# Weight units loaded in pairs into a deeper ring, and a new order at the mixer's end

**Profiler page.** One profiled execution on the slowest core, in us unless ns is written; L12 is line 12 of the kernel. 1 busy time (PEld: TensorE's weight loads), 2 busy tenths in 40 slices (PEclk: granted clock), 3 DMA queues, 4 the chain that ended last, 5 costly groups with the idle time before them and its releaser, 6 DMA issues.

```text
span 1358.2 us, 21429 instructions
## 1 busy us (share of the span) xinstructions
PE 1317.6 (97%) x6926; PEld 1095.6 (81%) x6926; DVE 1063.9 (78%) x1281; ACT 974.1 (72%) x1377; POOL 91.9 (7%) x73
## 2 busy tenths in 40 slices
PE   7999999999999999999999999999999999999998
PEld 6998678888798977788888888778887788887886
DVE  5775765555477657898999988898988899988996
ACT  6678574444466886688877887787887788787784
POOL 0145100000001740000000000000000000000000
PEclk9999999999999999899999999999999999999999
DMA  9412265555252115599999999899999899998995
GB/s 331 139 63 79 80 216 187 187 186 184 85 184 91 63 48 170 204 357 336 338 366 381 337 356 349 294 368 369 336 356 336 305 378 353 352 356 320 360 372 196
DMA packets 97134, 351.92 MB, mean 259 GB/s; under 512 B 10928, under 2 KB 11712, under 8 KB 96896
## 3 DMA queue, kind: packets, MB, share of 16 engines
q1 hardware_dynamic: 96080, 348.23, 71.1%
q0 software_dynamic: 368, 1.57, 0.3%
q10 hardware_dynamic: 576, 0.70, 0.2%
HBM read 348.62 MB, written 1.84 MB: 258 GB/s over the span
## 4 chain that ended last, share of the span: by engine, by line
PE 85%; DVE 6%; ACT 3%; issue 3%; DMA 2%; POOL 0%; DVEq 0%; ACTq 0%; SPq 0%; POOLq 0%
PE bank L969 72%; DVE wlo L412 3%; PE bank L1322 2%; PE bank L1128 1%; PE bank L1387 1%; PE bank L1116 1%; DMA arena<-in_wst 1%; PE bank L1139 1%; ACT whi L407 1%; DMA raw<-in_wst 1%; PE bank L1408 1%; PE bank L1083 1%; PE bank L1397 0%; DMA vec<-in_vecs 0%; PE bank L1482 0%
## 5 line engine op out<-in xcount | busy, mean ns | idle before, releaser
L412 DVE TENSOR_TENSOR wlo<-raw,whi 128x1024 fp32r<-128x1024 f32 x460 | 556.4, 1231 | 76.9 <-ACT whi L407 72.6
L407 ACT ACTIVATE whi<-raw 128x1024 fp32r<-128x1024 f32 x460 | 482.2, 1056 | 113.7 <-PE bank L969 59.9
L969 PE MATMUL bank<-whi,xhi 128*128 128x512 f32 (+2 forms) x1016 | 403.8, 397 | 6.7 <-DVE wlo L412 5.3
L969 PE MATMUL bank<-whi,xlo 128*128 128x512 f32 (+2 forms) x1016 | 391.7, 386 | 0.0
L969 PE MATMUL bank<-wlo,xhi 128*128 128x512 f32 (+2 forms) x1016 | 389.8, 384 | 0.0
L412 DVE TENSOR_TENSOR wlo<-arena,whi 128x1024 fp32r<-128x1024 f32 x198 | 241.3, 1222 | 57.0 <-ACT whi L407 54.0
L407 ACT ACTIVATE whi<-arena 128x1024 fp32r<-128x1024 f32 x198 | 209.2, 1061 | 56.7 <-PE bank L969 44.1
L969 PEld LDWEIGHTS bank<-whi,xhi 128*128 128x128 f32 x1016 | 191.2, 188 | 44.3 <-issue 10.2
L969 PEld LDWEIGHTS bank<-whi,xlo 128*128 128x128 f32 x1016 | 191.1, 188 | 39.4
L969 PEld LDWEIGHTS bank<-wlo,xhi 128*128 128x128 f32 x1016 | 191.7, 189 | 36.7 <-issue 2.2
L969 PE MATMUL bank<-whi,hthi 128*128 128x512 f32 x432 | 171.9, 398 | 1.7 <-DVE htlo L1799 1.6
(11 more groups left out here) (288 smaller groups left out, 1235.8 us busy)
## 6 DMA issues: line engine op xcount, KB each, us to landing
raw<-in_wst SPq DMA_DIRECT2D x458, 512.0 KB, 5.3
arena<-in_wst SPq DMA_DIRECT2D x198, 512.0 KB, 5.2
con<-in_cons SPq DMA_DIRECT2D x1, 1414.0 KB, 11.0
h<-in_x SPq DMA_DIRECT2D x2, 512.0 KB, 4.5
lor<-in_lora SPq DMA_DIRECT2D x1, 768.0 KB, 12.4
ext_dram<-arena POOLq DMA_DIRECT2D x1, 768.0 KB, 7.4
bias<-ext_dram POOLq DMA_DIRECT2D x1, 512.0 KB, 5.8
out_h<-h SPq DMA_DIRECT2D x2, 256.0 KB, 2.6
```

What stands on the lines that cost most here:

```text
L407: e.activation(whi[:, n % HELD, used(n)], landing(n)[:, used(n)], ACT.Copy).then_inc(sem("w_high"), 1)
L412: e.tensor_tensor(wlo[:, n % HELD, used(n)], landing(n)[:, used(n)], whi[:, n % HELD, used(n)].bitcast(F32), ALU.subtract).then_inc(sem("w ...
L969: ins = mm(out_, a, b, start=start and n == 0, stop=stop_ and n == 2, skip_group_check=True)
```

**Starting point.**

- time, median of 3 runs: 1356.29 us (1354.78 to 1357.71)
- profiled execution, its own time: 1359.96 us
- its span: 1358.2 us
- TensorE products busy: 1317.6 us (97%)
- TensorE weight loads busy: 1095.6 us (81%)
- VectorE busy: 1063.9 us (78%)
- ScalarE busy: 974.1 us (72%)
- chain that ended last: TensorE 85%, VectorE 6%, ScalarE 3%, issue 3%, DMA 2%
- weight loads: 656 of 512 KB, 5.2 to 5.3 us from issue to landing (median)
- HBM read: 348.62 MB

**Reference program.**

```python
def reference(x, ...):
    h = x
    for layer in range(DEPTH):
        xn = _rms_norm(h, mix_norm_g[layer])
        za, zb, zc, zd = _split(xn @ w_in[layer], SEGMENTS)
        ya = _mixer_dilated(za, ...)
        yb = _mixer_conv(zb, ...)      # GLU, causal depthwise conv, layer norm per 64 channels, silu
        yc = _mixer_rwkv7(zc, ...)
        yd = _mixer_gla(zd, ...)
        h = h + jnp.concatenate([ya, yb, yc, yd], axis=-1) @ w_out[layer]
        hn = _rms_norm(h, ffn_norm_g[layer])
        h = h + (_swiglu(hn, wg, wu, wd) if layer == 0 else _moe(hn, router, wg, wu, wd))
    return h

def _swiglu(x, wg, wu, wd):
    return (jax.nn.silu(x @ wg) * (x @ wu)) @ wd
```

**Change tried.** Two units, adjacent on the host, are loaded by one DMA of 1 MB. `lay_out` stores the pairs so that each of the 128 rows has 8 KB in one piece. The ring stays at 6 slots in the dense part and has 12 in the experts; the 8 slots beyond `raw` lie at the arena's end, and slots 6 and up are first loaded once the feed-forward part's rows begin (`h_part`). The mixers' units are still loaded singly. At the mixer's end the mean and the variance product of mixer B are issued earlier on TensorE, the low parts of units 28 to 31 and of the attention rows change places with B's steps on VectorE, and ScalarE takes the attention rows' high part after B's logarithm, exponential and table load. Some semaphores are merged.

```diff
-RING = 6
+RING = {0: 6, 1: 12}
+EARLY = 6
...
+        def slots(n, count):
+
+            L = 0 if n < LAYER1_AT else 1
+            s = (n - (DENSE_AT, MOE_AT)[L]) % RING[L]
+            if s < RAW:
+                return raw[:, s:s + count, :].rearrange("p a c -> p (a c)")
+            o = arena.shape[1] - (s // 2 - 1) * 2 * UC + s % 2 * UC
+            return arena[:, o:o + count * UC]
...
+        def landed(n):
+
+            if n < LAYER1_AT:
+                m = (n - DENSE_AT) // 2
+                return m % 3, 16 * (m // 3 + 1)
+            m = (n - MOE_AT) // 2
+            return m % 6, 16 * (m // 6 + 1) + (16 * (F_UNITS // 6) if m % 6 < 3 else 0)
+
         def hi(e, n, reg=None):
 
-            e.wait_ge(sem(f"raw_in{n % RING}"), at(reg, 16 * F_UNITS // RING, 16 * (n // RING + 1)))
+            if n < DENSE_AT or LAYER1_AT <= n < MOE_AT:
+                m = n if n < DENSE_AT else n - F_UNITS
+                e.wait_ge(sem(f"raw_in{m % RAW}"), 16 * (m // RAW + 1))
+            else:
+                k, v = landed(n)
+                e.wait_ge(sem(f"pair_in{k}"), at(reg, 16 * F_UNITS // RING[1], v))
...
             def first_ring(first, layer):
-                for i in range(RING):
+                for i in range(0, RING[layer], 2):
+                    n = first + i
                     if i == RAW:
                         sp.wait_ge(sem("C_oc"), layer + 1)
-                    load(first + i, RAW if i < RAW else RING, first + i)
+                    if i == EARLY:
+                        sp.wait_ge(sem("h_part"), 6 * layer + 1)
+                    if i < RAW:
+                        sp.wait_ge(sem("w_split"), n + 2 - RAW)
+                    sp.dma_start(slots(n, 2), wst[n // 2]).then_inc(sem(f"pair_in{landed(n)[0]}"), 16)
+
+            def stream(first, count, source, depth):
+                assert count % depth == 0 and first % 2 == 0 and source % 2 == 0
+
+                with sp.Fori(0, count // depth) as r:
+                    for i in range(0, depth, 2):
+                        n = first + i
+                        sp.wait_ge(sem("w_split"), r * depth + (n + 2 - depth))
+                        sp.dma_start(slots(n, 2), wst[bass.ds(r * (depth // 2) + (source + i) // 2, 1)]
+                                     .rearrange("a p c -> p (a c)")).then_inc(sem(f"pair_in{landed(n)[0]}"), 16)
...
@@ ScalarE, mixer's end @@
                 hi(e, unit(L, 31))
-                y_high(L, 2, "A_pv")
 
                 e.wait_ge(sem("B_var"), L + 1)
-                act(sqB, two(2), ACT.Ln, bias=C("eps", 2, 3)).then_inc(sem("B_ln"), 1)
-                e.wait_ge(sem("B_ln"), L + 1)
+                act(sqB, two(2), ACT.Ln, bias=C("eps", 2, 3)).then_inc(sem("B_rs"), 1)
+                e.wait_ge(sem("B_rs"), 2 * L + 1)
                 act(sqB, sqB, ACT.Exp, scale=-0.5).then_inc(sem("B_rs"), 1)
                 tables(SET_SILU)
+                y_high(L, 2, "A_pv")
                 e.wait_ge(sem("B_norm"), L + 1)
...
@@ TensorE, mixer's end @@
                 turn_p(0, 0)
+                e.wait_ge(sem("B_add"), (CW + 1) * (L + 1))
+                e.wait_ge(sem("C_ln"), L + 1)
+                mm(bank[2][:, :], blk, acc, start=True, stop=True).then_inc(sem("B_mean"), 1)
                 e.wait_ge(sem("A_p"), T * (L + 1))
                 turn_p(1, 6)
                 turn_p(2, 7)
                 project(L, 1)
+                e.wait_ge(sem("B_xc"), L + 1)
+                mm(bank[2][:, :], blk, sqB, start=True, stop=True).then_inc(sem("B_var"), 1)
                 e.wait_ge(sem("A_pt"), 3 * (L + 1))
...
                 ins.then_inc(sem("A_pv"), 1)
-                e.wait_ge(sem("B_add"), (CW + 1) * (L + 1))
-                e.wait_ge(sem("C_ln"), L + 1)
-                mm(bank[2][:, :], blk, acc, start=True, stop=True).then_inc(sem("B_mean"), 1)
-                e.wait_ge(sem("B_xc"), L + 1)
-                mm(bank[2][:, :], blk, sqB, start=True, stop=True).then_inc(sem("B_var"), 1)
                 project(L, 2)
                 project(L, 3)
...
@@ VectorE, mixer's end @@
                 y_low(L, 1, "y_C")
-                los(L, 26, 28)
-                los(L, 28, 30)
-                y_low(L, 2, "A_pv")
                 e.wait_ge(sem("B_mean"), L + 1)
                 ch(tt(acc, acc, two(2), ALU.subtract))
                 tt(sqB, acc, acc, ALU.mult).then_inc(sem("B_xc"), 1)
+                los(L, 28, 30)
                 los(L, 30, 32)
-                e.wait_ge(sem("B_rs"), L + 1)
+                y_low(L, 2, "A_pv")
+                e.wait_ge(sem("B_rs"), 2 * L + 2)
                 tt(acc, acc, sqB, ALU.mult).then_inc(sem("B_norm"), 1)
...
@@ lay_out @@
-            "relb": np.repeat(np.asarray(i["rel_bias"], f).T.reshape(P, 1), P, 1), "wst": wst}
+            "relb": np.repeat(np.asarray(i["rel_bias"], f).T.reshape(P, 1), P, 1),
+            "wst": np.ascontiguousarray(wst.reshape(-1, 2, P, UC).transpose(0, 2, 1, 3)).reshape(-1, P, 2 * UC)}
```

More of the change, by code:

```diff
@@ L53 @@
 AGAIN_AT = MAIN_UNITS
-assert F_UNITS % HELD == 0 and F_UNITS % RING == 0 and RING > RAW
+assert F_UNITS % HELD == 0 and F_UNITS % RING[0] == 0 and 2 * F_UNITS % RING[1] == 0 and RING[0] > RAW == 4
 _A, _B, _C, _D = 0, 768, 1280, 2176
@@ L92 @@
 NEG = -1e30
+EXT_COPIED = 5
 SET_SIGMOID, SET_SQRT, SET_LN_EXP, SET_SILU = 2, 3, 6, 18
@@ L311, in build @@
         gate = am(T, 1)
-        assert am.at <= R_AT and R_AT + (2 * P + 2 * D) * T <= arena.shape[1] - (RING - RAW) * UC
+        assert am.at <= R_AT and R_AT + (2 * P + 2 * D) * T <= arena.shape[1] - (RING[1] - RAW) * UC
         sel = sel_r[:, :, :, :].bitcast(F32)
@@ L316, in build @@
         bkt, ext, rel = aext(3 * P), aext(4, 3 * P), aext(P)
-        more_raw = Area(arena, arena.shape[1] - (RING - RAW) * UC)(RING - RAW, UC)
+        def slots(n, count):
[5 more added lines that the diff above has]
+            return arena[:, o:o + count * UC]
         def landing(n):
@@ L325, in landing @@
                 return raw[:, (n - LAYER1_AT) % RAW, :]
-            s = (n - (DENSE_AT if n < LAYER1_AT else MOE_AT)) % RING
-            return raw[:, s, :] if s < RAW else more_raw[:, s - RAW, :]
+            return slots(n, 1)
         def used(n):
@@ L469, in _, with one @@
                 sp.dma_start(h[:, t, :], x[t * P:(t + 1) * P, :]).then_inc(sem(f"x_in{t}"), 16)
+            def one(n):
+                return wst[n // 2][:, n % 2 * UC:(n % 2 + 1) * UC]
             for n in range(RAW):
-                sp.dma_start(raw[:, n, :], wst[n]).then_inc(sem(f"raw_in{n}"), 16)
+                sp.dma_start(raw[:, n, :], one(n)).then_inc(sem(f"raw_in{n}"), 16)
             sp.dma_start(con[:, FIRST:], cons[:, FIRST:NCON]).then_inc(sem("con2_in"), 16)
@@ L476, in _ @@
             o, n = CON["buckets"]
[L477 to L487, removed]
-                    for i in range(RING):
[L489 to L492, removed]
+            sp.dma_start(bkt, cons[:, o:o + n]).then_inc(sem("con2_in"), 16)
@@ L494, in mixer_units @@
+            sp.dma_start(rel, relb).then_inc(sem("con2_in"), 16)
             def mixer_units(first, done):
                 for u in range(done, LAYER_UNITS):
-                    load(first + u, RAW, first + u)
+                    n = first + u
+                    m = n if n < DENSE_AT else n - F_UNITS
+                    sp.wait_ge(sem("w_split"), n + 1 - RAW)
+                    sp.dma_start(landing(n)[:, used(n)], one(n)[:, used(n)]).then_inc(sem(f"raw_in{m % RAW}"), 16)
             def first_ring(first, layer):
-                for i in range(RING):
+                for i in range(0, RING[layer], 2):
+                    n = first + i
@@ L504, in _ @@
             mixer_units(0, RAW)
             first_ring(DENSE_AT, 0)
-            stream(DENSE_AT + RING, F_UNITS - RING, DENSE_AT + RING)
+            stream(DENSE_AT + RING[0], F_UNITS - RING[0], DENSE_AT + RING[0], RING[0])
             mixer_units(LAYER1_AT, 0)
             first_ring(MOE_AT, 1)
-            stream(MOE_AT + RING, NE * F_UNITS - RING, MOE_AT + RING)
+            stream(MOE_AT + RING[1], NE * F_UNITS - RING[1], MOE_AT + RING[1], RING[1])
             for k in range(2):
@@ L513, in _ @@
             with sp.If(sp.value_load(over[0:1, 0:1], min_val=0, max_val=S) > P):
-                stream(AGAIN_AT, NE * F_UNITS, MOE_AT)
+                stream(AGAIN_AT, NE * F_UNITS, MOE_AT, RING[1])
                 sp.wait_ge(sem("M_acc"), 8 * NE)
@@ L585, in bias @@
             def bias():
-                e.wait_ge(sem("ext_mm"), 1)
+                e.wait_ge(sem("ext"), 1)
                 for hh in range(4):
-                    act(ext[:, hh, :], bank[2 + hh][:, 0:3 * P], ACT.Copy).then_inc(sem("ext_sb"), 1)
+                    act(ext[:, hh, :], bank[2 + hh][:, 0:3 * P], ACT.Copy).then_inc(sem("ext"), 1)
             def mixers(L):
@@ L661, in mixers @@
                 e.wait_ge(sem("D_abs"), L + 1)
-                act(els, els, ACT.Exp).then_inc(sem("D_e"), 1)
```

(20 more changed lines are left out.)

**Forecast.** The prediction took TensorE to bound the kernel, with the DMA engines nearly as full in the experts. Mixer's end and weight stream gave 1356.3 - 2.6 - 2.0 = 1351.7 us, 8 times in 10 between 1346 and 1357.

**Outcome.** New time over old: 1.0065, so slower.

The changed kernel takes 1365.72 us (median of 5 runs, 1363.65 to 1366.55) against 1356.84 us before (5 runs beside it, 1354.78 to 1358.13): 8.9 us more, a ratio of 1.0065 with a 95% interval of 1.0052 to 1.0077. The profiled execution has a span of 1364.7 us against 1358.2, with a mean granted TensorE clock of 0.986 of full speed (0.982 to 0.987 in the five runs) against 0.992.

A forecast was written before the change was run, and what follows sets the result against it.

The forecast's parts named there:

- account of the mixer's end: After the attention product: two VectorE convolution steps leave TensorE's wait, variance product moved, not removed; 2.6 us for both layers.
- The gain at the mixer's end: Convolution steps of 0.60 and 0.70 us move under the projection before, saving 1.30 us per layer.
- way to the slower side: 1 MB transfers lengthen loop turns; attention rows behind table load cost 1 us per layer; about 1360 us; slower 0.12.
- The weight stream: Experts' loop turn: twelve slots let loads run on while VectorE stands still for 3.82 us; about 2 us gained.
- the harm that was feared of 1 MB transfers: Experts' loop: they hold back each pair's first unit and queued instruction loads, lengthening each turn by 1 to 2 us.

**Why the prediction was wrong.**

The prediction was 1351.7 us, 4.6 us faster, with 0.62 on faster; measured were 1365.72 us, 8.9 us slower than the kernel before.

**The main cause** is a move that the prediction did not price at all: the split of weight unit 27 (1.22 us on VectorE) was put into the serial chain of mixer C, ahead of a state step for which TensorE waits. The extract of the diff shows only that `los(L, 26, 28)` leaves its old place behind mixer C's last rows. The lines that take it up are

```diff
-                    a, b = ((19, 19), (19, 20), (20, 21), (21, 23), (23, 24), (24, 26))[l]
+                    a, b = ((19, 19), (19, 20), (20, 21), (21, 23), (23, 24), (24, 27))[l]
...
                 transfer(2)
+                los(L, 27, 28)
```

The step of the prediction that failed is its account of the mixer's end, which counted what leaves the chain (two steps of VectorE) and took the reordering as otherwise free. With this split and that of unit 26 moved alone, in the kernel before, the time is 1364.72 against 1357.28 us, 7.4 us more. With unit 27's split alone moved back in the changed kernel, it is 1355.28 us, 10.4 under the changed kernel and no slower than the kernel before beside it (1356.41). The parts add up roughly: 10.4 to 10.7 us for the split in the changed kernel, less 2.3 that the new loads bring, for a measured 8.9. Why the same split cost 7.4 us in the kernel before and some 3 more in the changed one is open.

**Why 1.22 us became some 3.7 us per layer.** First, at this place GpSimd runs products with operands in SBUF, and of VectorE's instructions with two SBUF operands one more now overlaps them: 1.77 us in place of 0.74 for the same instruction, so that the next state step comes 2.1 us later. By the Trainium skill, "SBUF — State Buffer", the section "SBUF: two separate sides", VectorE with two SBUF inputs and a GpSimd instruction that reads SBUF exclude each other for the whole instruction. The trace agrees in that the product ends only after GpSimd's has ended. But it ends 0.55 us after it and takes 0.74 where it runs ahead, so by the trace, whose spans on GpSimd are rough, about 0.2 us of it fell beside GpSimd's. Second, TensorE's wait of 2.0 us was followed in seven of eight cases by a fall of its granted clock to 0.50, while the short products that come next are on the chain. By the Trainium skill, "TensorE: Matmul & The Clock Gate", the section "What's actually happening", the clock follows how busy the array has lately been. The windows of layer 1 agree, with 3.01 of 5 us busy ahead of the fall and 4.43 of 5 us where there was none; in layer 0 of the changed kernel 3.01 of 5 us busy was not followed by a fall. The mixer's end (from the last 24 products of the input projection to the last two output projections) took, over both layers and all eight kernels:

| unit 27's split | mixer's end, us (layer 0, layer 1) | mean |
|---|---|---|
| behind mixer C's last rows | 53.66, 53.05 (kernel before); 52.52, 52.94 (changed, units 26 and 27 put back); 53.06, 53.03 (new loads alone); 52.57, 52.54 (changed, unit 27 put back) | 52.9 |
| in mixer C's chain | 54.70, 56.96 (changed); 56.88, 57.16 (new order alone); 56.05, 57.01 (the moves of units 26 and 27 alone); 57.07, 57.04 (changed, unit 27 two instructions later) | 56.6 |

The difference of the means, 3.7 us, is 7.4 for two layers, as much as the two splits alone cost in the timed runs. The changed kernel's layer 0 (54.70) is the one case of eight in which the granted clock stayed at 1.00; it shows the split without the clock, about 2.1 us over the 52.6 of the changed kernel with unit 27's split put back. That the clock's fall follows the wait rests on these eight against eight; nothing here held the clock apart from the wait.

**The gain at the mixer's end was mis-sized.** Forecast were 1.30 us per layer, since the two convolution steps leave the chain. With the new order and unit 27's split at its old place the mixer's end is only about 0.6 us shorter (means of four: 52.6 against 53.2 us). The steps did leave, with TensorE's wait of 1.7 us for them, and ScalarE's took their place: the attention rows' high part now stands behind the logarithm, the exponential and a table load. The chain of the changed kernel with unit 27's split put back (start, us, what):

```profile
163.06 0.87 PE bank L1313 x2
...
163.96 0.70 ACT arena L807
...
164.68 0.63 ACT arena L809
...
165.33 1.28 ACT L556
...
166.62 0.61 ACT xhi L611
...
167.25 0.70 DVE xlo L1593
```

L1313 is the variance product; ScalarE's logarithm, exponential and table load follow it, then the rows' high part. Once the attention products are done TensorE waits 2.3 us for these rows. The prediction had named this order as its way to the slower side, at 1 us per layer and nothing saved. In the timed runs nothing was saved: with the new loads, and units 26 and 27 at their old places, it is 1355.05 us with the rest of the new order and 1354.97 us with the old order.

The traces suggest where the last 0.6 us per layer went. The 48 products of the last two projections come right behind this wait. In the five kernels with the new order they took 11.2 us four times, with the clock at 1.00, and 12.8 us six times, with a fall to 0.50 at their start. In the three with the old order they took 11.0 us five times and 11.9 us, with such a fall, once. No run held the clock apart from the wait here, so this is an account and not shown.

**The weight stream was right in kind.** Forecast were 2 us from a ring that lets loads run on while VectorE stands still at the loop's turn. From the first long group of 42 products of expert 0 to the end, four kernels with twelve slots took 701.3 to 701.8 us and three with six slots 703.6 to 708.0. The changed kernel itself took 705.8, in part as its clock fell at both turns of the loop (0.73 and 0.78 over 4 us): eight products took 3.42 and 2.74 us there, against 2.25 to 2.27 at the turns of the four others. A cost that comes with the new loads eats part of the gain. At the start the units are loaded singly, and a single unit is now read as rows of 4 KB out of 8 KB. The first four loads of units, from issue to landing, in the kernel before:

```profile
DMA to landing us min/median/max: 6.0/7.6/8.5
```

and in the changed one:

```profile
DMA to landing us min/median/max: 7.1/8.5/9.1
```

Over all kernels the median is 7.5 to 7.6 us in the three with the old layout and 7.9 to 8.6 in the five with the new. The group of 24 products near 50 us starts at 49.5 to 50.3 us in the former and at 51.3 to 51.9 in the latter, 1.6 us later. That the row pitch causes it, and not another part of the new loads, was not tried. All the new loads together are worth 2.3 us (1354.97 against 1357.28), near the 2 us forecast; the harm that was feared of 1 MB transfers, longer turns of the loop, did not show (3.37 us of "issue" at the turn, 3.82 before).

**A stretch that misleads.** Between the two profiled executions, layer 1's norm and first inputs differ by 3.12 us, as the clock fell there to 0.50 in the changed kernel's and stayed at 1.00 in the other. This is not the change: the stretch took 49.1 to 52.2 us over the eight kernels, 52.20 with the new loads alone (1354.97 us) and 49.68 with the new order alone (1367.15 us), so it goes with neither part and not with the time.

**What to carry to other kernels.**

When a diff moves a filler instruction into a serial chain, price the place and not the instruction: look at which engine waits for the next step of the chain, what the neighbouring engine is doing at that moment, and whether the wait is followed by a fall of the clock. An off-chain instruction goes where its engine already waits: unit 26's split, ahead of a wait of over 6 us, cost nothing that the times could tell, and about 0.4 us of a TensorE wait in the trace, by way of GpSimd and ScalarE. Unit 27's split of the same 1.22 us, put one step further, cost some 3.7 us per layer. An order that takes work of one engine off the chain is only worth what the next engine in line lets through, here ScalarE with 2.6 us of logarithm, exponential and table load.

**What the runs showed of the hardware.**

- A VectorE instruction of two SBUF operands that starts during a GpSimd product of SBUF operands ends about 0.55 us after the latter for 128x512 operands: 1.65, 1.77 and 1.64 us, where such instructions took 0.70 to 0.74 alone. A 128x1024 split took 2.30 in place of 1.22 us and ended 1.08 us after GpSimd's product. GpSimd's product is stretched too where it meets VectorE's, 2.15 in place of 1.31 us.
- The same idle time of TensorE did not always bring the same clock: 3.01 of 5 us busy was followed by a granted clock of 0.50 in layer 1 and by 1.00 in layer 0 of the same execution (there 140 to 150 us). A difference of one profile each, of 2 to 3 us, can be this alone.
- Loads of 1 MB in rows of 8 KB took 5.0 to 5.2 us from issue to landing (median), loads of 512 KB in rows of 4 KB 5.2 to 5.3; the queue's packets took 68.3% of the engines' span in place of 71.1% for the same 348.2 MB.
